# One shared weight buffer for five projection phases, filled ahead with the next phase's first column block

### Which function is being tuned?

```python
# layer 0: h = x*(1+scale)+shift
proj = h @ w_in            # a_w_in: q (512), k (512), v (1024), output gate (1024), gates (8)
...                        # mLSTM mixer, hierarchical MoE
x = layer_norm(ALPHA * x + (1.0 + g2) * y, ln_g[l, 1], ln_b[l, 1])      # "combine"
kv = (x @ b_w_kv).reshape(bsz, s, 2, B_GROUPS, B_HEADS, B_HEAD_DIM)     # 2 x 1536 columns
k_sh, v_sh = rope(kv[:, :, 0], positions), kv[:, :, 1]
# layer 1: h = x*(1+scale)+shift
q = rope((h @ w_q).reshape(...), positions)                             # b_w_q: 1536 columns
```

### Which lines change?

A tile `first_w` (four pieces, 2 MB) and its four semaphores live for the whole kernel. It is the ring of raw pieces of every projection, now four deep, and when a phase has split its last piece, SP loads into it the first column block of the next projection: modulation loads that of "vo", "vo" that of project_qk, project_qk that of "k", "k" that of "v", "v" that of "q". The load stands on SP behind a wait for the last piece and ahead of the loop over token tiles. In the combine within "k", the tile z is now the tile x1 itself, and the load of x1 waits for the normalised rows instead of the end of the use of y.

```diff
+class FirstWeights:
+    WK, NPF = 2, KD // 2
+    def __init__(self, nc):
+        self.w = nc.sbuf_tensor("first_w", [P, self.NPF, self.WK, CH], F32).__enter__()
+        self.w_in = [nc.semaphore(f"first_w_in{n}").__enter__() for n in range(self.NPF)]
+    def load(self, sp, w_dram, col0):
+        rows = w_dram.rearrange("(p k) n -> p k n", k=KD)
+        for n in range(self.NPF):
+            sp.dma_start(self.w[:, n, :, :], rows[:, n * self.WK:(n + 1) * self.WK, col0:col0 + CH]).then_inc(self.w_in[n], 16)
+    def wait(self, eng, n, first):
+        eng.wait_ge(self.w_in[n % self.NPF], 16 * (first + n // self.NPF + 1))
...
 # modulation, SP
                 chunks(sp, step)
+                fw.load(sp, d["a_w_in"][0], 2 * QK)
                 tables.finish(sp)
...
 # project_qk
-        wst = ph.sb("wst", [P, KD, WC])
+        wst = ph.sb("wst", [P, KD, WC - QK])
...
-                    sp.dma_start(wst[:, k:k + WK, 0:QK], w_dram[:, k:k + WK, 0:QK]).then_inc(wq_in[g], 16)
...
+                sp.wait_ge(wlo_ready, NP)
+                fw.load(sp, d["b_w_kv"], 0)
...
-                    act.wait_ge(wq_in[g], 16)
+                    fw.wait(act, g, 4)
...
 # Combine
-        self.z = ph.sb("z", [P, 2, D])
+        self.z = self.x1
...
         def load(c, j):
-            wait_from(sp, self.y_used, c - 1)
+            wait_from(sp, self.x2_ready, c - 1)
...
 # project
-        WR, WK = 3, 2
-        wst = ph.sb("wst", [P, WR, WK, CH])
+        WK = 2
...
+        NPF, use = fw.NPF, {"vo": 0, "k": 5, "v": 8, "q": 11}[which]
+        following = {"vo": (lambda: d["a_w_in"][0], 0), "k": (lambda: d["b_w_kv"], QW), "v": (lambda: d["b_w_q"][0], 0), "q": None}[which]
...
                 def weights():
                     for n, (rows, cut) in enumerate(pieces):
-                        if n >= WR:
-                            sp.wait_ge(wlo_ready, n - WR + 1)
-                        sp.dma_start(wst[:, n % WR, :, :], w_rows[:, rows, col0 + cut.start:col0 + cut.stop]).then_inc(w_in[n % WR], 16)
+                        if n >= NPF:
+                            sp.wait_ge(wlo_ready, n - NPF + 1)
+                            sp.dma_start(raw(n), w_rows[:, rows, col0 + cut.start:col0 + cut.stop]).then_inc(fw.w_in[n % NPF], 16)
+                    if following:
+                        sp.wait_ge(wlo_ready, len(pieces))
+                        fw.load(sp, following[0](), following[1])
...
-                        act.wait_ge(w_in[n % WR], 16 * (n // WR + 1))
-                        nc.scalar.activation(ws[:, 0, rows, cut], wst[:, n % WR, :, :], ACT.Copy).then_inc(whi_ready, 1)
+                        fw.wait(act, n, use)
+                        nc.scalar.activation(ws[:, 0, rows, cut], raw(n), ACT.Copy).then_inc(whi_ready, 1)
```

More of the change, by code:

```diff
@@ L193, in angles, with modulation @@
         dve.drain().then_inc(self.r_ready, 1)
-def modulation(nc, d):
+def modulation(nc, d, fw):
     NCH = 6 * D // CH
@@ L302, in load_mod_columns, with project_qk @@
         eng.dma_start(cols[:, j, :], d["mod"][l, kind * D:(kind + 1) * D].rearrange("(p k) -> p k", k=KD)).then_inc(sem, 16)
-def project_qk(nc, d):
+class FirstWeights:
[9 more added lines that the diff above has]
+        eng.wait_ge(self.w_in[n % self.NPF], 16 * (first + n // self.NPF + 1))
+def project_qk(nc, d, fw):
     NM = S // MACRO
@@ L327, in project_qk @@
         NP = KD // WK
-        wq_in, wk_in = [ph.sem(f"wq_in{g}") for g in range(NP)], [ph.sem(f"wk_in{g}") for g in range(NP)]
+        wk_in = [ph.sem(f"wk_in{g}") for g in range(NP)]
         h_in, hi_ready, lo_ready = ph.sem("h_in"), ph.sem("hi_ready"), ph.sem("lo_ready")
@@ L343, in _ @@
                 for g, k in enumerate(range(0, KD, WK)):
-                    sp.dma_start(wst[:, k:k + WK, 0:QK], w_dram[:, k:k + WK, 0:QK]).then_inc(wq_in[g], 16)
-                for g, k in enumerate(range(0, KD, WK)):
-                    sp.dma_start(wst[:, k:k + WK, QK:2 * QK], w_dram[:, k:k + WK, QK:2 * QK]).then_inc(wk_in[g], 16)
-                    sp.dma_start(wst[:, k:k + WK, 2 * QK:WC], w_dram[:, k:k + WK, A_PROJ - NGT:A_PROJ]).then_inc(wk_in[g], 16)
+                    sp.dma_start(wst[:, k:k + WK, 0:QK], w_dram[:, k:k + WK, QK:2 * QK]).then_inc(wk_in[g], 16)
+                    sp.dma_start(wst[:, k:k + WK, QK:WC - QK], w_dram[:, k:k + WK, A_PROJ - NGT:A_PROJ]).then_inc(wk_in[g], 16)
                 sp.dma_start(bias[:, :], d["a_b_gate"][0].rearrange("(h o) -> h o", o=1)).then_inc(b_in, 16)
+                sp.wait_ge(wlo_ready, NP)
+                fw.load(sp, d["b_w_kv"], 0)
                 def store(m, j):
@@ L403, in _ @@
                 for g in range(NP):
-                    act.wait_ge(wq_in[g], 16)
+                    fw.wait(act, g, 4)
                     rows = slice(g * WK, (g + 1) * WK)
-                    nc.scalar.activation(ws[:, 0, rows, 0:QK], wst[:, rows, 0:QK], ACT.Copy).then_inc(whi_ready, 1)
+                    nc.scalar.activation(ws[:, 0, rows, 0:QK], fw.w[:, g, :, :], ACT.Copy).then_inc(whi_ready, 1)
                 rows_hi(0, 0)
@@ L410, in _ @@
                     rows = slice(g * WK, (g + 1) * WK)
-                    nc.scalar.activation(ws[:, 0, rows, QK:WC], wst[:, rows, QK:WC], ACT.Copy).then_inc(whi_ready, 1)
+                    nc.scalar.activation(ws[:, 0, rows, QK:WC], wst[:, rows, :], ACT.Copy).then_inc(whi_ready, 1)
                 def step(m, j):
@@ L432, in weights_lo @@
                         rows = slice(g * WK, (g + 1) * WK)
-                        nc.vector.tensor_tensor(ws[:, 1, rows, cut], wst[:, rows, cut], ws[:, 0, rows, cut], ALU.subtract).then_inc(wlo_ready, 1)
+                        raw = wst[:, rows, :] if before else fw.w[:, g, :, :]
+                        nc.vector.tensor_tensor(ws[:, 1, rows, cut], raw, ws[:, 0, rows, cut], ALU.subtract).then_inc(wlo_ready, 1)
                 def rows_lo(m, j):
@@ L1928, in _, with project @@
                 straight(dve, [(total, 0), (normalise, -1)])
-def project(nc, d, which):
+def project(nc, d, which, fw):
     first_layer = which == "vo"
@@ L1955, in project @@
         x_in, st = ([ph.sem(f"{n}{j}") for j in range(2)] for n in ("x_in", "st"))
-        w_in = [ph.sem(f"w_in{j}") for j in range(WR)]
         if modulated:
@@ L1982, in project, with raw @@
         pieces = [(slice(k, k + WK), slice(g * CH, (g + 1) * CH)) for g in range(NBK) for k in range(0, KD, WK)]
+        NPF, use = fw.NPF, {"vo": 0, "k": 5, "v": 8, "q": 11}[which]
+        following = {"vo": (lambda: d["a_w_in"][0], 0), "k": (lambda: d["b_w_kv"], QW), "v": (lambda: d["b_w_q"][0], 0), "q": None}[which]
+        def raw(n):
+            return fw.w[:, n % NPF, :, :]
         def xT(j):
@@ L2178, in weights_lo @@
                         dve.wait_ge(whi_ready, n + 1)
-                        v.tensor_tensor(ws[:, 1, rows, cut], wst[:, n % WR, :, :], ws[:, 0, rows, cut], ALU.subtract).then_inc(wlo_ready, 1)
+                        v.tensor_tensor(ws[:, 1, rows, cut], raw(n), ws[:, 0, rows, cut], ALU.subtract).then_inc(wlo_ready, 1)
                 if lm:
@@ L2478, in trunk @@
     d["pool_dma"] = pool_dma.__getitem__
-    modulation(nc, d)
-    project(nc, d, "vo")
-    project_qk(nc, d)
+    fw = FirstWeights(nc)
+    modulation(nc, d, fw)
+    project(nc, d, "vo", fw)
+    project_qk(nc, d, fw)
     gate_rows(nc, d)
@@ L2484, in trunk @@
         if l == 1:
-            project(nc, d, "k")
-            project(nc, d, "v")
-            project(nc, d, "q")
+            project(nc, d, "k", fw)
+            project(nc, d, "v", fw)
+            project(nc, d, "q", fw)
         with ExitStack() as stack:
```

### What did one profiled run look like?

The page is one execution under the profiler, slowest core; times in us unless marked ns, Lnnn a source line. Parts: engine busy times, 40 slices in busy tenths (PEclk is TensorE's granted clock), DMA queues, the critical chain, the costliest instruction groups (busy, mean ns, idle before and its releaser), DMA issues. The chain is left out here.

```text
span 4481.2 us, 53701 instructions
## 1 busy us (share of the span) xinstructions
PE 3873.1 (86%) x17436; PEld 2852.8 (64%) x17436; DVE 2152.8 (48%) x4720; ACT 1408.7 (31%) x2975; POOL 591.6 (13%) x469
## 2 busy tenths in 40 slices
PE   6999795979949999995996997998996949999990
PEld 1788574868835555554885775877885735555650
DVE  5100113765545555555764333224435845555557
ACT  1222211542213333332222113225565513333334
POOL 0111000110001112213540002331000001111103
PEclk8999896989959999997998998999998959999995
DMA  8322311642229999996545533215454329999997
GB/s 292 118 94 84 132 57 53 206 162 100 86 72 388 389 390 390 391 347 219 183 141 182 170 140 116 82 51 166 148 159 166 130 88 392 388 391 389 388 336 314
DMA packets 637045, 951.05 MB, mean 212 GB/s; under 512 B 41742, under 2 KB 499358, under 8 KB 615646
## 3 DMA queue, kind: packets, MB, share of 16 engines
q1 hardware_dynamic: 581902, 772.84, 49.8%
q0 software_dynamic: 27360, 99.63, 5.8%
q10 hardware_dynamic: 27648, 76.89, 4.3%
HBM read 746.62 MB, written 202.65 MB: 212 GB/s over the span
## 5 line engine op out<-in xcount | busy, mean ns | idle before, releaser
L1496 PE MATMUL ex_gu<-ex_wgu,ex_hT 128*128 128x512 f32 x2016 | 909.3, 594 | 10.6 <-DMA ex_wgu<-in_moe_w_up_dram 7.0
L1496 PEld LDWEIGHTS ex_gu<-ex_wgu,ex_hT 128*128 128x128 f32 x2016 | 374.4, 191 | 386.4 <-issue 376.3
L1623 DVE TENSOR_TENSOR ex_wds<-ex_wd,ex_wds 128x2048 fp32r<-128x2048 f32 x126 | 288.8, 2292 | 247.1 <-ACT ex_wds L1556 247.1
L1514 PE MATMUL ex_acc<-ex_wds,ex_aT 128*128 128x512 f32 x1512 | 384.9, 403 | 7.7 <-DVE ex_aT L1619 7.7
L2078 PE MATMUL pvo_mm<-pvo_ws,pvo_hT 128*128 128x512 f32 x1536 | 358.6, 394 | 22.3 <-POOL pvo_hT L2227 19.0
L2078 PEld LDWEIGHTS pvo_mm<-pvo_ws,pvo_hT 128*128 128x128 f32 x1536 | 290.6, 190 | 84.2 <-POOL pvo_hT L2227 19.9
L1514 PEld LDWEIGHTS ex_acc<-ex_wds,ex_aT 128*128 128x128 f32 x1512 | 277.9, 190 | 65.4 <-DVE ex_aT L1619 8.1
L971 PE MATMUL am_acc<-am_ws,am_yT 128*128 128x512 f32 x1152 | 295.1, 411 | 19.7 <-issue 15.0
L1571 ACT ACTIVATE ex_sg<-ex_gu 128x256 f32<-128x256 f32 x126 | 48.3, 383 | 831.7 <-PE ex_gu L1496 831.7
L2078 PE MATMUL pq_mm<-pq_ws,pq_hT 128*128 128x512 f32 x1152 | 268.9, 394 | 31.6 <-POOL pq_hT L2227 31.6
L2078 PE MATMUL pk_mm<-pk_ws,pk_hT 128*128 128x512 f32 x1152 | 277.1, 399 | 18.6 <-DVE pk_hT L2200 10.5
(11 more groups left out here) (328 smaller groups left out, 5653.9 us busy)
## 6 DMA issues: line engine op xcount, KB each, us to landing
ex_wgu<-in_moe_w_gate_dram SPq DMA_DIRECT2D x126, 1024.0 KB, 8.9
ex_wgu<-in_moe_w_up_dram SPq DMA_DIRECT2D x126, 1024.0 KB, 12.2
ex_wd<-in_moe_w_down_dram SPq DMA_DIRECT2D x126, 1024.0 KB, 7.1
ybuf_scratch<-ex_y ACTq DMA_DIRECT2D x126, 512.0 KB, 7.7
mod_w<-in_ada_w_dram SPq DMA_DIRECT2D x12, 2048.0 KB
pv_m_w<-in_ada_w_dram SPq DMA_DIRECT2D x16, 1536.0 KB, 7.8
vo_scratch<-pvo_vo SPq DMA_DIRECT2D x16, 1024.0 KB, 3.9
x_scratch<-am_x SPq DMA_DIRECT2D x32, 512.0 KB, 3.1
```

The lines of the kernel that those rows point to most:

```text
L1496: ins = nc.tensor.matmul(gu[j][:, :, :], hT[:, j, k, :], wgu[:, jw, k, :, :], start=(k == 0), stop=(k == KD - 1))
L1514: ins = nc.tensor.matmul(acc[half][:, :], aT[:, hi_a, k, :], wds[:, j, hi_w, k, half * CH:(half + 1) * CH], start=(k == 0 and n == 0), sto ...
L1623: nc.vector.tensor_tensor(wds[:, j, 1, :, :], wd[:, j, :, :], wds[:, j, 0, :, :], ALU.subtract).then_inc(wlo_ready, 1)
```

### How long did it take before?

| what | value |
|---|---|
| time, median of 3 runs | 4489.18 us (4477.66 to 4490.3) |
| time of the profiled execution | 4482.99 us |
| its span in the profile | 4481.2 us |
| granted PE clock, mean | 0.921 |
| PE busy | 3873.1 us (86%) |
| DVE busy | 2152.8 us (48%) |
| ACT busy | 1408.7 us (31%) |
| POOL busy | 591.6 us (13%) |
| DMA traffic | 951.05 MB, mean 212 GB/s |
| PE matmuls of pvo, pk, pv, pq (line 2078) | 358.6, 277.1, 269.7, 268.9 us |

### What was expected?

PE was taken to set a running phase's pace, so earlier starts end phases earlier; gains of 4 (vo), 9 (q), 4 (v), 2 (k) and 1 (project_qk) sum to 20 us, giving 4469 us, between 4457 and 4483.

### Faster or slower?

The edit hardly moved the run time (-0.41%).

The changed kernel takes 4467.17 us (median of 11 runs, 4460.41 to 4474.84) against 4487.08 us (11 runs, 4477.66 to 4493.57) for the kernel before, run beside it: a ratio of 0.9959, 95% interval 0.9951 to 0.9967, so it is faster by about 0.4%. The profiled execution has a span of 4465.5 us; before it was 4481.2 us. PE's busy time is 3870.9 us (before 3873.1 us): what changed is idle time.

The account below looks back on a forecast made before the run.

Parts of the forecast that it names:

- The deeper ring and the combine's in-place tile cost nothing once running: Steady part of the phases: no cost and no term in the sum, since each tile's x1 still comes an iteration ahead.
- vo: Start of this phase: PE starts some 8 us earlier, part given back by the late row store; 4 us gained.
- q: Start of this phase: nothing is loaded ahead there, so about 9 us of the earlier PE start are kept.
- v: Start moves some 7 us, but PE then waits for the modulation row, its weights queued behind q's load; 4 us gained.
- k: Start of this phase hangs on gathered rows, not weights: 2 us gained from less traffic and a freer DVE.
- project_qk: Start of this phase: rows of h, loaded beside the weights, are the next limit; 1 us gained.
- The other side: In k, loads waiting for normalised rows delay row stores, 2 to 3 us on each of 16 tiles; slower: chance 0.06.

### Why was the prediction right in its sum and wrong in its reason?

The prediction was 4469 us, from 20 us of gain by weights that lie ready when a projection phase begins; measured were 4467.17 us, 19.9 us less than before. The sum held by luck: two errors of about the same size met.

**Main cause.** The measured gain is that of the fourth buffer of raw weight pieces. With the four-deep ring alone, and no block loaded ahead, the kernel took 4467.10 us (95% interval of the ratio to the kernel before 0.9934 to 0.9967); with the blocks loaded ahead as the change does it, but only three pieces in flight, 4484.19 us, against 4486.75 us for the kernel before beside it (0.9981 to 1.0005). In one profiled execution each, the five phases together are 21.2 us shorter with the ring alone, 3.8 us with the loads ahead alone and 16.5 us with both. So the loads ahead, where the change puts them, are worth nothing in all that these runs can tell from zero: SP issues its DMAs in program order, the load ahead waits there for the last piece to be split (6.6 us in "vo"), and the transfers that the second and third tiles need stand behind it. With the loads ahead of "vo", "k" and "v" issued after SP's step for the second tile instead, the kernel took 4438.64 us, a further 28.5 us less.

- *"The deeper ring and the combine's in-place tile cost nothing once running"; neither had a term in the sum.* For the combine this held (the kernel before with the in-place tile alone took 4489.55 us, ratio 0.9997 to 1.0017). For the ring this is the step that failed most: it was judged for what it could cost and only in the steady part of a phase. At the start of a phase it brought about 20 us by itself (ratio 0.9951): 7.8 us in "vo", 7.2 in "q", 4.5 in "v", 1.8 in "k". With it SP leaves the loop over the weight pieces sooner: the row store of "vo" was issued 32.73 us into the phase, before 39.80 us.
- *"vo": PE starts some 8 us earlier, 4 us are kept.* PE started 8.1 us earlier (13.14 instead of 21.24 us into the phase) and 5.35 us were kept. The mechanism of the loss was the one named, the first tile's row store behind the load ahead. But with three pieces in flight nothing was kept (403.61 us against 403.37 us), so the kept part is the fourth buffer's.
- *"q": about 9 us are kept.* PE started 9.07 us earlier, as said; the phase gained 12.62 us. With three pieces in flight it gained 8.7 us (317.02 us), so the size was right for the load ahead, and the remainder comes with the fourth buffer: PE stood 3.06 us ahead of the second tile before, 1.99 us with three pieces in flight, and not at all with four.
- *"v": the start moves by some 7 us, 4 us are kept.* The start moved by 7.2 us, 0.4 us were kept, no more than "v" differed by when the same code ran again (0.48 us). That the modulation weights are queued behind the load for "q" was seen and priced too low: they were asked for 27.59 us into the phase, hardly sooner than before (29.06 us); once the load ahead was moved it was 18.81 us, and then "v" took 299.81 instead of 309.92 us.
- *"k": 2 us, and "each tile's x1 still comes an iteration ahead" (x1: the rows that the combine adds to).* "k" became 5.09 us longer. The sentence holds from the fourth tile on; the third tile's x1 is asked for at the head of SP's loop, behind the load ahead, and DVE waited 9.38 us for it. With the load ahead moved, DVE did not wait and "k" took 360.22 us. The term had the wrong sign, and the sum did not count SP's order in this phase at all.
- *project_qk: 1 us.* It was 3.3 us: the rows of h were the next limit, as said, but ACT could take them 11.02 us into the phase (489.77 - 478.75), while before, it took them behind the fourth weight piece, at 14.33 us (498.52 - 484.19).
- *The other side: 2 to 3 us on each tile of "k" from loads that wait for the normalised rows.* It did not come: in the kernel before with the in-place tile and its later loads alone, "k" took 365.74 us, before it 365.54 us. ACT does wait longer for its row stores (74.8 us over 12 waits in the changed kernel, 78.6 us over 12 with the in-place tile alone, 7.1 us in one before), but that idle time lies off PE's path: from the second tile to the end "k" took 294.84 us, before 295.09 us.

The Trainium skill, page "DMA: Bandwidth & Descriptors", section "Rules for kernel authors", advises to issue a DMA early, compute, and wait on its semaphore late. For the pieces themselves this case agrees: ACT began with them 2.83 us into "vo" (83.56 - 80.73), where it had begun after 8.05 us (88.87 - 80.82). An early issue in front of transfers that are needed sooner gave that back, as the 28.5 us show.

### What carries over to other kernels?

Before a load for a later phase is placed, list what stands behind it on the same issuing engine, and put it behind the transfers that the next two or three tiles need; a semaphore wait in front of it holds up all of them. Judge the depth of a ring at the start of a phase as well as in its steady part: a buffer more lets SP leave the weight loop sooner, and so brings all that SP issues after it. When a change has several parts, price each of them on the first few tiles: a sum that comes out right says nothing about which part earned it.

### What was not expected of the hardware?

The 2 MB in front of one transfer cost that transfer little: the first row store of "vo" (0.5 MB) was waited for until 8.33 us after its issue with the load ahead before it, 7.85 us with the load moved behind it, and 9.30 us in the kernel before, which loads nothing ahead. All three are slow for such a store: the 15 others of the phase, in the kernel with the load moved, landed after a median of 3.2 us, at most 4.1 us. In order of issue the slow one falls between the last weight pieces and the next tiles' rows; that these slow it is not shown.
